# Back substitution of a blocked triangular inverse: 96 stationary columns instead of 32 in each matmul

**Profiler page.** How to read it: one execution, slowest core, us unless ns; L and a number is a source line. 1 busy time by engine, 2 the same in 40 slices (tenths; PEclk the granted TensorE clock), 3 DMA queues, 4 the chain that set the end, 5 groups by cost and what they waited for, 6 DMA issues and landing times.

```text
span 1587.9 us, 25084 instructions
## 1 busy us (share of the span) xinstructions
PE 1551.1 (98%) x9960; PEld 1469.4 (93%) x9960; DVE 1002.2 (63%) x1729; ACT 801.7 (50%) x1659; POOL 351.6 (22%) x273
## 2 busy tenths in 40 slices
PE   8999999999999999999999999999999999999997
PEld 3699999999999999999869999999999999999886
DVE  3679787786878779696944774465467631333444
ACT  5264665746566574655535666456536720311211
POOL 2131223222212322211221121221122211242110
PEclk9999999999999999999999999999999999999999
DMA  9221222120122213012341122122212261353123
GB/s 320 69 64 28 74 59 74 31 99 21 42 74 59 74 31 99 21 43 73 98 131 43 48 77 62 42 77 61 77 55 62 102 215 42 101 164 125 55 80 133
DMA packets 116000, 127.27 MB, mean 80 GB/s; under 512 B 6478, under 2 KB 97447, under 8 KB 115883
## 3 DMA queue, kind: packets, MB, share of 16 engines
q1 hardware_dynamic: 115594, 125.34, 24.9%
q10 hardware_dynamic: 288, 0.33, 0.1%
HBM read 105.56 MB, written 20.09 MB: 79 GB/s over the span
## 4 chain that ended last, share of the span: by engine, by line
PE 47%; DMA 2%; ACT 1%; DVE 1%; issue 0%; POOL 0%; DVEq 0%; POOLq 0%; SPq 0%; ACTq 0%
PE mb L124 14%; PE mb L126 14%; PE mb L125 14%; DMA padded_rows<-branch_a 1%; PE db L1029 1%; PE db L124 1%; PE db L126 1%; PE db L125 1%; DMA w<-in_w_proj_b 0%; DVE h_lo L2043 0%; PE db L1065 0%; PE db L1130 0%; DMA d_v<-in_w_mod 0%; PE db L1054 0%; PE db L1140 0%
## 5 line engine op out<-in xcount | busy, mean ns | idle before, releaser
L124 PE MATMUL mb<-h_hi,w_hi 128*128 128x384 f32 x1088 | 363.9, 334 | 1.8 <-POOL w_lo L1709 1.1
L125 PE MATMUL mb<-h_lo,w_hi 128*128 128x384 f32 x1088 | 363.5, 334 | 0.0
L126 PE MATMUL mb<-h_hi,w_lo 128*128 128x384 f32 x1088 | 363.5, 334 | 0.0
L124 PE MATMUL db<-h_hi,w_hi 128*128 128x384 f32 x808 | 284.9, 353 | 5.1 <-ACT d_row L548 2.7
L126 PE MATMUL db<-h_hi,w_lo 128*128 128x384 f32 x808 | 270.8, 335 | 0.0
L125 PE MATMUL db<-h_lo,w_hi 128*128 128x384 f32 x808 | 270.5, 335 | 0.0
L1709 POOL TENSOR_TENSOR w_lo<-w,w_hi 128x1024 fp32r<-128x1024 f32 x47 | 128.2, 2728 | 464.8 <-ACT w_hi L1738 464.8
L124 PEld LDWEIGHTS mb<-h_hi,w_hi 128*128 128x128 f32 x1088 | 204.2, 188 | 2.7 <-POOL w_lo L1709 1.4
L125 PEld LDWEIGHTS mb<-h_lo,w_hi 128*128 128x128 f32 x1088 | 204.2, 188 | 0.0
L126 PEld LDWEIGHTS mb<-h_hi,w_lo 128*128 128x128 f32 x1088 | 204.2, 188 | 0.0
L124 PEld LDWEIGHTS db<-h_hi,w_hi 128*128 128x128 f32 x808 | 152.2, 188 | 9.7 <-ACT padded_rows L548 2.7
(11 more groups left out here) (307 smaller groups left out, 2964.1 us busy)
## 6 DMA issues: line engine op xcount, KB each, us to landing
w<-in_w_in SPq DMA_DIRECT2D x48, 512.0 KB, 4.2
d_dt<-decay_rows SPq DMA_DIRECT2D x16, 576.0 KB, 5.7
d_qg<-decay_rows SPq DMA_DIRECT2D x16, 512.0 KB, 7.7
w<-in_w_gate SPq DMA_DIRECT2D x16, 512.0 KB, 4.0
branch_a<-d_kq SPq DMA_DIRECT2D x8, 576.0 KB, 3.3
branch_b<-l_z SPq DMA_DIRECT2D x8, 576.0 KB, 2.8
merge_gates_b<-l_gates SPq DMA_DIRECT2D x8, 576.0 KB, 5.2
m_in<-merge_gates_b SPq DMA_DIRECT2D x8, 576.0 KB
```

The lines of the kernel that those rows point to most:

```text
L124: pe.matmul(out, hi, rhi, start=(k == 0), stop=False)
L125: pe.matmul(out, hi, rlo, start=False, stop=False)
L126: return pe.matmul(out, lo, rhi, start=False, stop=(last and stop))
```

**Timings so far.**

- median of 3 runs: 1589.69 us (1587.7 to 1589.75)
- the profiled execution's own time: 1589.69 us
- its span in the trace: 1587.9 us
- TensorE matmul busy: 1551.1 us, 98% of the span
- TensorE weight load busy: 1469.4 us, 93%
- VectorE / ScalarE / GpSimd busy: 1002.2 / 801.7 / 351.6 us
- granted TensorE clock: 0.999 of full speed
- DMA: 80 GB/s in the mean

**Reference program.**

```python
def delta_rule_chunked(q, k, v, g, beta, s0):
    ...
    a_mat = jnp.where(strict, jnp.einsum('bhnik,bhnjk->bhnij', kb, k) * decay, 0.0)
    lower = a_mat + jnp.eye(CHUNK, dtype=f32)
    rhs = jnp.concatenate([v * beta, kb * jnp.exp(g)[..., None]], axis=-1)
    sol = lax.linalg.triangular_solve(lower, rhs, left_side=True, lower=True, unit_diagonal=True)
    ...
    def step(s, xs):
        w_c, u_c, qg_c, qk_c, kd_c, dl_c = xs
        v_new = u_c - jnp.einsum('bhck,bhkv->bhcv', w_c, s)
        o_c = jnp.einsum('bhck,bhkv->bhcv', qg_c, s) + jnp.einsum('bhcj,bhjv->bhcv', qk_c, v_new)
        s = s * dl_c[..., None, None] + jnp.einsum('bhck,bhcv->bhkv', kd_c, v_new)
        return s, o_c
    ...

def trunk_layer(x, mod, s_af, s_ab, s_bf, s_bb, col_major, p):
    ...
    proj = h @ p['w_in']
    qkv, z_a, x_b, z_b, gate_cols = jnp.split(proj, [OFF_QKV, OFF_ZA, OFF_XB, OFF_ZB], axis=-1)
    o_a, sfa, sba = gdn_branch(qkv, z_a, gate_cols, p, s_af, s_ab)
    ...
```

**Patch.** The stationary operand of every back-substitution matmul becomes 96 columns of `umat` (`rc[d]`: columns 0 to 95 forward, 32 to 127 backward) in place of the 32 of the block row wanted. The result fills rows 0 to 95 of the PSUM bank instead of 32 rows at the block's own place; the wanted 32 are among them, for the backward direction 32 rows lower than before, and `back_out` reads them from there (`prow`) and writes them to the same place of the inverse as before (`irow`). The moving operand, the number of matmuls and the waits are the same.

```diff
                     dst = (w1, w2)[d]
-                    irow = (3 - level) * B if d == 0 else level * B
+                    prow = (3 - level) * B if d == 0 else (level - 1) * B
+                    irow = prow if d == 0 else level * B
                     col = (4 - level) * B if d == 0 else 0
...
                         act.activation(dst[irow:irow + B, d * NT + t0:d * NT + t1, col:col + width],
-                                       back_bank(level, d, p)[irow:irow + B, 0:(t1 - t0) * width].rearrange(
+                                       back_bank(level, d, p)[prow:prow + B, 0:(t1 - t0) * width].rearrange(
                                            "p (t c) -> p t c", c=width), ACT.Copy).then_inc(S["it_out"], 1)
...
                 def back(level, d):
                     width = level * B
-                    row0 = (3 - level) * B if d == 0 else level * B
                     col = (4 - level) * B if d == 0 else 0
                     parts = ((0, NT),) if level == 1 else ((0, 5), (5, NT))
                     for p, (t0, t1) in enumerate(parts):
                         for t in range(t0, t1):
-                            mm = pe.matmul(back_bank(level, d, p)[row0:row0 + B, (t - t0) * width:(t - t0 + 1) * width],
-                                           umat[:, d * NT + t, row0:row0 + B], vinv(d, t)[:, col:col + width],
+                            mm = pe.matmul(back_bank(level, d, p)[0:3 * B, (t - t0) * width:(t - t0 + 1) * width],
+                                           umat[:, d * NT + t, rc[d]], vinv(d, t)[:, col:col + width],
                                            start=True, stop=True)
                         mm.then_inc(S["it"], 1)
```

**Predicted.** TensorE was taken to bound the program (98% busy, full clock). Wider loads add 22 us, the d_vk wait absorbs 10 and shrinking idle time 1: +11 us, 1601 us, range 1595 to 1611.

**After the run.** New time over old: 1.009, so slower.

The change makes the kernel slower by 0.9%: 1602.59 us (1601.48 to 1606.38) against 1588.7 us (1587.0 to 1589.75) for the kernel before beside it, a ratio of 1.009 with a 95% interval of 1.0073 to 1.0108. The prediction was 1601 us. The profiled execution has a span of 1601.1 us, with TensorE 98% busy as before.

A forecast was written before the change was run, and what follows sets the result against it.

The forecast's parts named there:

- its two main terms: Wider weight loads in the back-substitution matmuls add 22 us; TensorE's wait for VectorE's d_vk takes back some 10 us.
- The loads set the pace: Back-substitution matmuls: 96-column loads need about 80 ns, so every level takes 2.9 to 3.1 us, 2.8 us more per head.
- The growth was put down to the load alone: Solve's three levels: wider loads add about 1.75, 1.0 and 0.1 us per head; ScalarE's evictions keep their size.
- Part is given back in a wait that TensorE had anyway: Behind the solve, a later TensorE uses up its d_vk wait: about 1.4 us in each of seven heads, some 10 us.
- The idle time before each level goes: The 0.25 us TensorE's loads sit idle before these groups, 6.1 us in all, may shrink by a microsecond or two.
- the granted clock: TensorE's clock was taken to be at full speed everywhere; no time was reckoned for it.
- The sum: Whole program: 22 - 10 - 1 = +11 us, 1601 us.
- 22 less 1: Wider loads add 22 us over 8 heads; less idle time of the loads before these groups takes off 1 us.
- its three terms: Growth per head of back-substitution levels 1, 2 and 3: about 1.75, 1.0 and 0.1 us.

**Why the prediction was right, and where its steps were off.**

The time came out near the forecast (1601 us predicted, 1602.59 measured), and its two main terms were of the right kind. The main cause is the width of the weight load: in these streams of load and matmul pairs the slower of the two sets the pace, and 96-column fp32 loads come 85 ns apart, about as slow as 96 moving columns (83 ns). That lengthens the solve by 2.94 us in each of 8 heads, 23.5 us, and about half of it falls into time that TensorE waited anyway. Part of the hit is luck, because steps that were off made up for each other.

*The loads set the pace: right, a little too small.* The prediction put each of the three levels of back substitution (32, 64 and 96 moving columns, 36 matmul records each) at 2.9 to 3.1 us. In head 1 they went from 1.23, 2.00 and 2.86 us to 3.17, 3.19 and 3.22 us. By the starts of single records, the spacing went from 32, 56 and 83 ns to 85 ns, whatever moves. A limit on the columns moved or on the results written would grow with the moving columns, and this does not; the 128-column loads of the off-diagonal products (L1054), which move 96 columns too, are 112 ns apart. With level 1 alone widened, that level took 3.17 us and the other two stayed at 2.00 and 2.86 us. The Trainium skill, page "TensorE: Matmul & The Clock Gate", section "LDWEIGHTS (loading the stationary operand)", gives a load's time as its columns divided by 1.2, in ns. That makes an estimate of 80 ns for 96 columns, and the trace agrees to within 5 ns.

*The growth was put down to the load alone: not quite.* Of 3.49 us per head by the lengths of the levels, 0.59 us came from the place; the other 2.9 us, the width's, are what the prediction summed (2.85). While the two directions wrote different PSUM rows, the last records of one ran beside the first of the other (11 records in 0.30 us at the turn, 6 or 7 elsewhere). With 96 columns, as with 32 columns all at rows 0 to 31, this overlap is gone. With the place alone changed the program took 1589.01 us against 1588.87, because the 0.59 us fell into a wait (the loads' wait for d_vk shrank from 11.7 to 7.8 us); behind the wide loads no such wait is left, and it adds to the cost. ScalarE's copies across rows cost nothing to be seen: they are busy for 35.9 us in all after the change and were for 35.8 us before. The Trainium skill, page "TensorEngine Tiling (Array Packing)", section "Key Properties", says that different tiles can load weights and multiply in parallel; the trace of the kernel before agrees, with those 11 records.

*Part is given back in a wait that TensorE had anyway: right, and larger than reckoned.* The prediction reckoned some 10 us, from the 11.7 us that TensorE's loads sat idle until VectorE's d_vk, an operand of the first step of the recurrence, and named one holder, VectorE's scaled queries. With seven eighths of these left out, the kernel before won only 2.7 us, because another operand of that step, ScalarE's d_vn, held by the rounding of a weight block, was late by almost as much (7.0 us of a new wait). With that rounding moved out of the way too it took 1576.8 us instead of 1589.2, so the room is about 12 us. The kernel after the change won nothing by the same two edits (1602.09 us), and the distance between the two grew from 13.9 to 25.3 us.

*The idle time before each level goes: right.* For the weight loads it fell from 6.1 to 0.4 us. With 32 columns kept and only the place moved it stayed at 6.0 us, and with level 1 alone widened 4.1 us were left, before the two narrow levels, so it came with the narrow load. The matmuls gained less: from the start of the matmul ahead to that of the level it was 0.27 us and became 0.17, some 2 us over 24 levels.

*A term was missing: the granted clock.* The prediction took full speed from one profiled execution (0.999). In the profiled execution after the change the clock fell to half for some 3.4 us behind level 1 of two heads, and each of these heads took 1.57 us longer. The mean clock after the change was 0.996 against 0.9974 before. After the change, the two executions at 0.998 took 1599.3 us in the mean and the three at 0.995 took 1604.4 us, 1.7 us for each 0.001, so the 0.0014 are worth an estimated 2.4 us of the 13.9. Why the clock fell more often stays open. Both falls of that execution stand behind level 1, with its short matmuls and wide loads; but with level 1 alone widened the mean clock of ten executions was 0.998, no lower than before, and one execution of the widened kernel (with the two edits above) had a fall outside the solve.

*The sum: partly luck.* By the starts in the traces, the solve grew by 2.94 us a head at full clock, 23.5 us over 8 heads, where the prediction had 22 less 1 (its three terms make 22.8, rounded down to 22). Less a room of about 12 us, where it had 10, and with an estimated 2.4 us for the clock, where it had nothing, that is some 14 us, against 13.9 measured and 11 predicted. The growth and the room were both too small by some 2 us and cancel; what is left is about the clock.

**What to carry to other kernels.**

In fp32 streams like these, price a matmul by the longer of its load and its moving columns. Widening the stationary operand is nearly free up to the number of columns that move: at level 3 it added 0.06 us to what the place had cost. Beyond that it costs the difference to the whole load: at level 1, 1.85 us on top of 1.32. Before counting a cost on the busiest engine, look for the wait behind it, and take the releaser in the profile as the last of several: here how much the wait could absorb showed only when both helpers behind it were moved. And check a sum term by term: this one came close although several of its terms were off.

**What the runs showed of the hardware beyond that.**

Two streams of 32-column matmuls that write different PSUM rows overlap at the turn from one to the other, by 0.09, 0.20 and 0.30 us per turn for 32, 64 and 96 moving columns. And TensorE's weight loads sat idle for about 0.25 us before each group of 32-column loads that followed 128-column ones, 6.0 us in all, wherever their results went; before the 96-column groups there was next to none (0.4 us in all). The Trainium skill, page "TensorEngine Tiling (Array Packing)", section "Key Properties", says that a change of the tiling mode drains TensorE, and the idle time that went with the 32-column groups agrees with it.
